# A hybrid attention and recurrence layer on one core: values become the weights, probabilities stream, and head norms are taken by block-mean products

### Which function is being tuned?

```python
proj = h @ w_in                      # split into fq, fk, fv, ff, hq, hf, hi, hg, pu
# attention, per head: F = cumsum(log_sigmoid(ff + bias))
logits = q @ k.T * Dh ** -0.5 + F[t] - F[s]      # causal mask
o_fox = head_rms_norm(softmax(logits) @ v, fox_norm_g)
# recurrence, per head: S_t = diag(f_t) S_{t-1} + k_t v_t^T, o_t = S_t^T q_t, k = 1 - f
o_hgrn = head_rms_norm(hgrn2_chunkwise(silu(hq), 1 - f, hi, log(f)), hgrn_norm_g) * silu(hg)
o_pool = pooled_means_minus_token @ pool_w * pool_scale
y = concatenate([o_fox, o_hgrn, o_pool]) @ w_out
x = x + (1 + gate1) * y
# then: top-1 group, top-2 experts of it, SwiGLU experts; final rms_norm
```

### Which lines change?

q and k are stored after the projection as a rounded part (hi) and a remainder (lo), written to DRAM, and loaded for each head into two stacked operands; scores come from two fp32r products instead of one float32 product. A first set of fp32r products (`fox_max`, hi by hi only) gives the row maxima of the next head; these are transposed on TensorE, copied and sent by DMA into one row of the query operand. The scores proper are made transposed (keys on partitions, queries streaming) in 12 units a head, so the exponential is already in the form that streams against the values as weights. The values carry a block of 64 ones columns beside each head's 64, so the softmax sums stand in the other half of the output's partitions. The causal mask is added by a product with an identity. Norms are taken from squares by a product with a block-mean matrix and a Ln and an Exp on ScalarE. The recurrence's outputs are made transposed as well, with the norm of each pair inside the loop over pairs. The transposes ahead of the output projection are gone, and that projection takes its contraction blocks in another order, the last recurrence block last. The scans of the recurrence (`decays`) move into attention; ScalarE's table loads are written by hand. The clearing of the recurrence's state tiles moves behind attention.

```diff
+        def unit_columns(u):
+            half, k = (0, u) if u < 4 else (1, u - 4)
+            first = max(P * k, HALF * half)
+            return half, k, first, HALF * (half + 1) - first
...
-            def load_pair(i, first):
...
+            def load_head(h):
+                s, rows = h % 2, slice(HD * h, HD * (h + 1))
+                for dst, src in ((ka[s][0:HD, :], hi_rows[1, rows, :]),
+                                 (qa[s][0:HD, :], hi_rows[0, rows, :]),
+                                 (ka[s][HD:HD + 1, :], f_rows[h:h + 1, :]),
+                                 (kb[s][0:HD, :], hi_rows[1, rows, :]),
+                                 (kb[s][HD:P, :], lo_rows[1, rows, :]),
+                                 (qb[s][0:HD, :], lo_rows[0, rows, :]),
+                                 (qb[s][HD:P, :], hi_rows[0, rows, :])):
+                    sp.dma_start(dst.bitcast(F32), src).then_inc(qk_in[s], 16)
+            def load_max(h):
+                sp.wait_ge(nm_up, h + 1)
+                sp.dma_start(qa[h % 2][HD + 1:HD + 2, :].bitcast(F32), nmax_row[:].bitcast(F32)).then_inc(nm_in, 16)
+            sp.wait_ge(qk_rows, 2)
+            load_head(0)
+            load_head(1)
+            load_max(0)
+            for h in range(1, NH):
+                load_max(h)
+                if h + 1 < NH:
+                    sp.wait_ge(st_done, UNITS * h)
+                    load_head(h + 1)
...
-            def fox_scores(i, n, first):
-                e, q = n // 8, n % 8
+            for s in range(3):
+                proj_block(s, 3 + s)
+            pe.wait_ge(f_up, 3)
+            for t in range(T):
+                m = tr(PS[:, 7, t * NH:(t + 1) * NH], f_low[:, tokens(t)], ident[0:NH, 0:NH])
+            m.then_inc(fl_T, 1)
+            for b in range(6, NB):
+                proj_block(b % 3, b)
+            def fox_max(h, q):
+                s = h % 2
                 if q == 0:
-                    pe.wait_ge(qk_in[e], 64 * i + 64)
-                if not first or n >= 2:
-                    pe.wait_ge(p_up, 16 * i + n - 1)
-                w = (q + 1) * P
-                for c in range((w + 511) // 512):
-                    u = min(w - 512 * c, 512)
-                    m = mm(PS[:, n % 2 * 2 + c, 0:u], QA[e][:, tokens(q)],
-                           KA[e][:, 512 * c:512 * c + u], start=True, stop=True)
+                    pe.wait_ge(qk_in[s], 112 * (h // 2) + 112)
+                    if h >= 1:
+                        pe.wait_ge(nm_up, h)
+                if q >= 2:
+                    pe.wait_ge(max_up, T * h + (q - 1 if q < 4 else q))
+                banks = [q % 2] if q < 4 else [0, 1]
+                for c, bank in enumerate(banks):
+                    w = min((q + 1) * P - CH * c, CH)
+                    last = c == len(banks) - 1
+                    mm(PS[:, bank, 0:w], qa[s][0:HD + 1, tokens(q)],
+                       ka[s][0:HD + 1, CH * c:CH * c + w], start=True, stop=not last)
+                m = mm(PS[:, bank, w - P:w], ident_r[:], later_r[:, 0, :], start=False, stop=True)
                 m.then_inc(s_done, 1)
...
-            def fox_transpose(i, n, first):
...
+            def fox_turn_max(h):
+                pe.wait_ge(max_up, T * (h + 1))
+                tr(PS[0:T, 0, 0:P], nmax[:, h % 2, :], ident[:]).then_inc(nm_T, 1)
+            def fox_unit(h, u):
+                s, v = h % 2, UNITS * h + u
+                half, k, first, w = unit_columns(u)
+                if u == 0:
+                    pe.wait_ge(nm_in, 16 * h + 16)
+                if v >= 2:
+                    pe.wait_ge(p_up, v - 1)
+                o = PS[:, 2 + v % 2, 0:w]
+                diagonal = first == P * k
+                mm(o, ka[s][0:HD + 2, tokens(k)], qa[s][0:HD + 2, first:first + w], start=True,
+                   stop=False)
+                m = mm(o, kb[s][:, tokens(k)], qb[s][:, first:first + w], start=False,
+                       stop=not diagonal)
+                if diagonal:
+                    m = mm(o[:, 0:P], ident_r[:], later_r[:, 1, :], start=False, stop=True)
+                m.then_inc(st_done, 1)
+            def fox_values(h, half, k):
+                o = PS[:, 4 + half, :]
+                pe.wait_ge(p_up, UNITS * h + 4 * half + k + 1)
+                if k == 0 and h >= 1:
+                    pe.wait_ge(o_out, 2 * h - 1 + half)
+                first = max(P * k - HALF * half, 0)
+                last = 4 * half + 3
+                m = mm(o[:, first:HALF], VA[:, k, value_blocks(h), :].rearrange("p b d -> p (b d)"),
+                       probs[half][k][:, 0:HALF - first], start=(k == 0), stop=(k == last))
+                if k == last:
+                    m.then_inc(pv_done, 1)
+            def fox_squares(i, half):
+                pe.wait_ge(o_out, 4 * i + 3 + half)
+                if i >= 1:
+                    pe.wait_ge(fx_up, 2 * i - 1 + half)
+                if i == PAIRS - 1:
+                    pe.wait_ge(pool_out, 2)
+                cols = slice(HALF * half, HALF * (half + 1))
+                mm(PS[:, 6 + half, :], mean_blk[:], o_sq[:, cols], start=True, stop=False)
+                mm(PS[:, 6 + half, :], eps_blk[:], l_sq[:, cols], start=False, stop=True)\
+                    .then_inc(ss_mm, 1)
...
+            pe.wait_ge(qk_rows, 2)
+            for q in range(T):
+                fox_max(0, q)
+            fox_turn_max(0)
+            for h in range(NH):
+                for u in range(UNITS):
+                    fox_unit(h, u)
+                    if u < 4 and h >= 1:
+                        fox_values(h - 1, 1, 4 + u)
+                    if 4 <= u < 8:
+                        fox_values(h, 0, u - 4)
+                    if u >= 8:
+                        fox_values(h, 1, u - 8)
+                    if u >= 4 and h + 1 < NH:
+                        fox_max(h + 1, u - 4)
+                    if h >= 2 and h % 2 == 0:
+                        if u == 3:
+                            fox_squares(h // 2 - 1, 0)
+                        if u == 8:
+                            fox_squares(h // 2 - 1, 1)
+                    if h == NH - 1 and u in (5, 9):
+                        pool_product(u // 9)
+                if h + 1 < NH:
+                    fox_turn_max(h + 1)
+            fox_squares(PAIRS - 1, 0)
+            for k in range(4, T):
+                fox_values(NH - 1, 1, k)
+            pe.wait_ge(nm_up, NH)
...
-                        mm(o, qe[i % 2][:, tokens(c)], states[:, c, :], start=True, stop=False)
+                        mm(o, states[:, c, :], qe[i % 2][:, tokens(c)], start=True, stop=False)
                     for e in range(2):
-                        m = mm(o[:, HD * e:HD * (e + 1)], scores[i % 2][:, e, c, :],
-                               HI[:, c, P * i + HD * e:P * i + HD * (e + 1)],
-                               start=(c == 0), stop=(c == 0 or e == 1))
+                        m = mm(o[HD * e:HD * (e + 1), :], HI[:, c, P * i + HD * e:P * i + HD * (e + 1)],
+                               scores[i % 2][:, e, c, :], start=(c == 0), stop=True)
                 m.then_inc(ho_mm, 1)
+            def output_squares(i):
+                pe.wait_ge(ho_out, i + 1)
+                pe.wait_ge(st_up, i + 1)
+                for h in range(2):
+                    m = mm(PS[:, 6 + h, :], mean_blk[:], ho_sq[:, HALF * h:HALF * (h + 1)],
+                           start=True, stop=True)
+                m.then_inc(hs_mm, 1)
...
-            for j in range(4 * PAIRS):
...
+            output_squares(PAIRS - 1)
...
-                for k in range(K):
-                    w = wo_a[:, k, :] if k < 6 else wo_b[:, k - 6, :]
+                for n, k in enumerate((0, 1, 2, 6, 7, 3, 4, 5)):
+                    if t == 0 and k == 5:
+                        pe.wait_ge(hm_up, PAIRS)
+                        pe.wait_ge(ho_out, PAIRS)
+                    w = (wo_q, wo_k, wo_b)[k // 3][:, k % 3, :]
                     for h in range(2):
                         m = mm(PS[:, t % 2 * 2 + h, :], PT[:, k, tokens(t)],
-                               w[:, h * CH:(h + 1) * CH], start=(k == 0), stop=(k == K - 1))
+                               w[:, h * CH:(h + 1) * CH], start=(n == 0), stop=(n == K - 1))
...
+            def fox_prob(h, u):
+                v = UNITS * h + u
+                half, k, first, w = unit_columns(u)
+                act.wait_ge(st_done, v + 1)
+                if h >= 1 and u in (0, 4):
+                    act.wait_ge(pv_done, 2 * h - 1 + half)
+                A(probs[half][k][:, 0:w], PS[:, 2 + v % 2, 0:w], ACT.Exp,
+                  bias=f_bias[:, k, h:h + 1]).then_inc(p_up, 1)
+            def fox_out(h, half):
+                own = slice(HD * (h % 2), HD * (h % 2 + 1))
+                other = slice(HD * (1 - h % 2), HD * (2 - h % 2))
+                cols, o = slice(HALF * half, HALF * (half + 1)), PS[:, 4 + half, :]
+                act.wait_ge(pv_done, 2 * h + half + 1)
+                if h >= 2:
```

(180 more changed lines are left out.)

403 lines of the change are left out of this document (179 added, 224 removed).

### What did one profiled run look like?

How to read it: one execution, slowest core, us unless ns; L and a number is a source line. 1 busy time by engine, 2 the same in 40 slices (tenths; PEclk the granted TensorE clock), 3 DMA queues, 4 the chain that set the end, 5 groups by cost and what they waited for, 6 DMA issues and landing times.

```text
span 1464.2 us, 18033 instructions
## 1 busy us (share of the span) xinstructions
PE 1228.8 (84%) x6132; PEld 974.2 (67%) x6132; DVE 931.7 (64%) x1139; ACT 696.4 (48%) x951; POOL 598.8 (41%) x420
## 2 busy tenths in 40 slices
PE   3799899996999765649995489999999999999990
PEld 2689788885777565534553467777777777777770
DVE  4588421114454487551113489999999999999973
ACT  5501312123545544230111277777777777777752
POOL 5300000002900143123332166677777777777743
PEclk9889999998999888769997699999999999999995
DMA  9746112110110002041111699989766363545417
GB/s 315 220 153 220 45 45 55 45 43 15 30 30 15 0 4 113 0 141 77 58 72 43 209 382 372 381 267 374 241 223 217 74 192 94 174 113 153 133 29 258
DMA packets 106268, 205.89 MB, mean 141 GB/s; under 512 B 4713, under 2 KB 48841, under 8 KB 106225
## 3 DMA queue, kind: packets, MB, share of 16 engines
q1 hardware_dynamic: 96066, 169.51, 33.0%
q0 software_dynamic: 9488, 33.20, 9.9%
q10 hardware_dynamic: 672, 2.62, 0.5%
HBM read 172.24 MB, written 29.93 MB: 138 GB/s over the span
## 4 chain that ended last, share of the span: by engine, by line
PE 63%; DVE 16%; DMA 7%; issue 7%; ACT 4%; POOL 1%; SPq 0%; DVEq 0%; ACTq 0%; POOLq 0%
PE PS L898 8%; PE PS L941 5%; PE PS L940 5%; PE PS L939 5%; DVE w_lo L1760 5%; PE PS L689 4%; PE PS L690 4%; PE PS L691 4%; PE PS L960 4%; PE PS L719 3%; PE PS L955 3%; PE PS L956 3%; PE PS L743 2%; DVE ada_sum L1345 2%; PE PS L928 2%
## 5 line engine op out<-in xcount | busy, mean ns | idle before, releaser
L939 PE MATMUL PS<-w_hi,XT_hi 128*128 128x512 f32 x496 | 200.3, 404 | 6.9 <-DVE w_lo L1760 5.4
L1760 DVE TENSOR_TENSOR w_lo<-wg,w_hi 128x1024 fp32r<-128x1024 f32 x93 | 190.3, 2075 | 9.0 <-ACT w_hi L1268 6.8
L941 PE MATMUL PS<-w_hi,XT_lo 128*128 128x512 f32 x496 | 194.9, 393 | 0.0
L940 PE MATMUL PS<-w_lo,XT_hi 128*128 128x512 f32 x496 | 194.7, 393 | 0.0
L1268 ACT ACTIVATE w_hi<-wu 128x1024 fp32r<-128x1024 f32 x124 | 131.5, 1063 | 77.6 <-PE PS L960 69.9
L2072 POOL TENSOR_TENSOR w_lo<-wu,w_hi 128x1024 fp32r<-128x1024 f32 x31 | 104.2, 3360 | 115.5 <-ACT w_hi L1268 115.5
L1760 DVE TENSOR_TENSOR w_lo<-wd,w_hi 128x1024 fp32r<-128x1024 f32 x93 | 149.3, 1631 | 1.5 <-ACT w_hi L1268 1.5
L1268 ACT ACTIVATE w_hi<-wg 128x1024 fp32r<-128x1024 f32 x124 | 124.5, 1059 | 22.9 <-DMA wg<-in_expert_w_gate 22.1
L1268 ACT ACTIVATE w_hi<-wd 128x1024 fp32r<-128x1024 f32 x124 | 124.1, 1062 | 0.6
L1925 POOL MEMSET head_ms<- 128x32 f32 x1 | 0.7, 657 | 287.4 <-DVE PT L1400 287.4
L2072 POOL TENSOR_TENSOR w_lo<-wd,w_hi 128x1024 fp32r<-128x1024 f32 x31 | 88.9, 2866 | 61.5 <-ACT w_hi L1268 61.5
(11 more groups left out here) (334 smaller groups left out, 2600.9 us busy)
## 6 DMA issues: line engine op xcount, KB each, us to landing
wg<-in_expert_w_gate SPq DMA_DIRECT2D x16, 2048.0 KB, 12.7
wu<-in_expert_w_up SPq DMA_DIRECT2D x16, 2048.0 KB, 13.2
wd<-in_expert_w_down SPq DMA_DIRECT2D x16, 2048.0 KB, 10.1
ada<-in_w_ada SPq DMA_DIRECT2D x16, 1024.0 KB, 5.2
w_t<-in_w_in SPq DMA_DIRECT2D x17, 512.0 KB, 3.9
ada_first<-in_w_ada SPq DMA_DIRECT2D x8, 1024.0 KB, 9.7
X<-in_x SPq DMA_DIRECT2D x1, 4096.0 KB, 13.9
acc_rows<-X SPq DMA_DIRECT2D x8, 512.0 KB, 2.6
```

What stands on the lines that cost most here:

```text
L939: mm(o, XT_hi[s][:, k, :], hi, start=(k == 0), stop=False)
L940: mm(o, XT_hi[s][:, k, :], lo, start=False, stop=False)
L941: m = mm(o, XT_lo[s][:, k, :], hi, start=False, stop=(k == K - 1))
L1760: return V.tensor_tensor(dst, src, hi.bitcast(F32), ALU.subtract)
```

### How long did it take before?

| quantity | value |
|---|---|
| median of 3 runs | 1466.23 us (1465.58 to 1466.32) |
| the profiled execution's own time | 1465.91 us |
| its span in the profile | 1464.2 us |
| mean granted clock of TensorE | 0.932 |
| PE busy (matmul) | 1228.8 us, 84% |
| DVE busy | 931.7 us, 64% |
| ACT busy | 696.4 us, 48% |
| POOL busy | 598.8 us, 41% |

### What was expected?

The prediction took TensorE to set the pace in attention. From 1466 us it took 28 us for norms and transposes, added 20 for a later recurrence, and took off a few for overlap: 1456 us, range 1437 to 1477 us.

### Faster or slower?

Slower: a run takes 1.7% more time than it did.

The changed kernel takes 1491.02 us (1490.39 to 1493.33, 4 runs) against 1465.9 us for the kernel before on the same chip: a ratio of 1.0166, 95% interval 1.0143 to 1.0190. It is slower by about 25 us, outside the range of 1437 to 1477 us.

A forecast was written before the change was run, and what follows sets the result against it.

The forecast's parts named there:

- Product time of a head: Attention, TensorE: 17.5 us of products a head against about 21.7, so 25 us less over six heads.
- The gap between heads: Attention: TensorE waits for last maximum, transpose, copy and DMA, 5 us, five times, 25 us.
- the strongest way to the other side: Attention: gaps between heads last 7 to 8 us, TensorE's clock falls in them, adding 25 us; time 1478 us.
- Loads that hold the maxima: Attention: the next head's seven transfers may hold the maxima 1 to 2 us more, some 7 us in all.
- The start of attention: Before the first unit: seven loads, serial maxima and their DMA, about 17 us later; 3 to 4 us come back.
- The recurrence (even within 3 us): Recurrence stage: loses two scans, gains squares, roots and scales; its length stays even within 3 us.
- Norms and transposes gone: Between recurrence and output projection: norms and transposes vanish, 4 to 5 us remain of 32.5, giving 28 us.

### Why was the prediction wrong?

It forecast 1456 us, 10 us faster; the change made the kernel 25 us slower (1465.9 to 1491.0 us).

**The main cause.** Two things made it slower. Between two heads of attention TensorE waits for the row of maxima of the head to come, and runs slowly after it. With that wait taken away (the query's forget sum subtracted in place of the maximum) and all product work kept, the kernel took 1465.7 us, the time of the kernel before; attention fell from 163.9 to 134.4 us. That one dependency made the difference between even and 25 us slower. The other is the recurrence, 21.0 us longer than before. With GpSimd's order in it changed as well, and three norms left out of it that the layer needs, the kernel took 1443.5 us.

**Where the forecast missed.** It had the recurrence begin 20 us later, last as long as before, and 28 us vanish behind it. Measured were 29 us, 21 us longer, and 24 us. So of the some 35 us between 1456 and 1491 us the recurrence made 21, attention 9 and the stage behind them 4.

**Product time of a head (17.5 us against 21.7, 25 us less in all): direction right, size half or less.** At a clock of 1.00 and without the wait, TensorE is busy 18.5 us a head and a head takes 20.0 us; before it took 21.8. The forecast took TensorE's work for the length of a head, and of the other 1.5 us one wait for VectorE's maximum makes 1.2. From the first unit to the last value product that is 121.9 us against the 132.0 us of attention before, 10 us less, the pooling products (3.4 us) now among them.

**The gap between heads (5 us, five times): right, even priced a little high.** It is 3.9 us, and 1.8 us of it the DMA.

**What was missed in it: the clock.** The sum let TensorE run at full speed after each gap. The fall of the clock stood only in the sentence on the strongest way to the other side, and there it was tied to gaps of 7 to 8 us. In the trace 3.9 us are enough: the granted clock is 0.54 for the next 6.7 us, by estimate 3.1 us lost (0.46 x 6.7) a head, 15 us in five heads. This is the step that failed in attention, beside the product time. That the idle time did it, not the loads at the same time, was shown by 18 filling products in the wait: the clock behind it stayed at 1.00 with the DMA engines 0.99 busy. The forecast had priced gaps and loads together at 32 us; with the slow clock the waits cost 27 us, as a head takes 25.5 us with its wait and 20.0 without. That the two are near each other is luck: the gaps themselves were 19.5 us, and the clock, put at nothing, made up for the rest.

**Loads that hold the maxima (7 us in all): not seen, for a reason that was not foreseen.** In the changed kernel the slow clock seems to have given the loads time to land. With the clock kept up by the filling products, they became the next wait, 8.2 us in four heads, and the time stayed at 1490.9 us.

**The start of attention (17 us later): right.** The first score product is at 380.7 us where the kernel before began at 365.6, 15.1 us later, most of it a serial pass of maxima at a clock of 0.50.

**The recurrence (even within 3 us): wrong, +21.0 us, and the step that missed by most.** It was weighed by adding up which engine gains and loses work; but each pair is a chain that goes through all engines, and work put into it lengthens it wherever it stands ahead of a link. With the norms of two pairs left out of the loop the stage was 7.2 us shorter (kernel 1485.3 us). With GpSimd's multiplication of the decayed queries behind the next level's it was 7.0 us shorter (1485.9 us): in the changed kernel that 2.8 us operation and a 0.7 us subtraction of VectorE collide at two places, the subtraction takes 2.8 us, and ScalarE and TensorE wait behind it, the latter's clock falling too. In the kernel before the subtraction on the path took 0.67 to 0.71 us beside the same operation of GpSimd, which was then the one drawn out, to 3.5 and 5.7 us. With the last attention norm left out of the first pair it was 3.5 us shorter (1488.2 us). That is 17.7 of the 21.0 us, and 17.6 with all of these in one kernel; the same recurrence differs by up to 2.3 us between kernels, so the single shares are no finer than that. The other 3.3 us were not taken apart; 3.0 of them lie between the first and the second pair's outputs (42.6 us against 39.6 before). The two kinds of share differ in worth: 10.7 us are norms that the kernel before made behind the recurrence, and 7.0 us come from the order in one queue and buy nothing.

The Trainium skill, "SBUF — State Buffer" (SBUF: two separate sides), describes the port pair that VectorE and GpSimd share as an exclusive lock, held for a whole instruction by the one that starts first; the trace agrees in that at both places of the changed kernel the subtraction lasted as long as GpSimd's operation (2.84 us against 2.84 and 2.82). Which one wins did not follow the recorded starts: in the kernel before GpSimd's record starts 0.02 us ahead of VectorE's, at 540.84 us, and VectorE's two subtractions took 0.67 us each, while GpSimd's operation was drawn out.

**Norms and transposes gone (28 us): mechanism right, size 24.0.** The prediction counted from 620.4 us, where a piece of the chain of waits ends; the last output product ends at 625.1 us. The same misreading made the recurrence before look 5 us shorter than its 115.5 us.

Together: +15.1 (start) - 10 (products) + 27 (waits and slow clock; with the waits gone the stage was 29.5 us shorter, of which 2.6 us fell to the start) - 2.7 (between attention and recurrence) + 21.0 (recurrence) - 24.0 (norms and transposes) - 2.0 (all behind them) = +24 us.

### What carries over to other kernels?

Before a dependency is put on TensorE's path between two blocks of products, price it as the wait and the slow stretch behind it: here a wait of 3.9 us came with 3.1 us lost behind it, 7 us, and a head was 5.5 us shorter without them. A small reduction that the next block needs should be finished a whole block ahead, or replaced by something known earlier. Here the query's own forget sum did the work of the maximum; the exponent is then no longer bounded by the subtraction, and no run here tried inputs with large scores. Stage times are to be cut at the last product of a stage in the timeline, not at a piece of the chain; and in a loop that is a chain through four engines, work is priced by where it stands in the chain, not by the room its engine has.

### What did the runs show of the hardware?

- A wait of 3.9 us with 0.40 us of TensorE's work in it was followed by 6.7 us at a granted clock of 0.54, and waits of 2.75 and 2.95 us each by 7 us at 0.76; waits of up to 1.3 us in the kernel before, and of 1.1 and 1.4 us for the loads, left it at 1.00.
- A VectorE subtraction of 128x512 with two SBUF inputs took 0.68 us alone and 2.84 us beside a GpSimd multiplication of 2.82 us, which took 2.34 us where nothing met it; moving the GpSimd operation by one place in its queue shortened the stage by 7.0 us.
- DMA at a share of 0.99 (215 GB/s) beside TensorE left the products' time and clock as they were: a product of 512 columns took 0.40 us beside it and 0.40 us without it, and the first four units took 4.15 us at 1.00.
